# A chain of three transformer blocks: next slab split by two engines, gating by groups, operands made earlier, roots and masks moved

### What is the reference?

```python
x = first_block(x, ...)    # pair attention, then a gated layer: u * (w_s @ v + b_s); each followed by a gated FFN
x = second_block(x, ...)   # recurrence over 8 chunks of 64 tokens, 16 heads:
                           #   keys / sqrt(sum k^2), decays exp(+-0.606 l), output centred, / sqrt(var + eps); then an FFN
x = third_block(x, ...)    # h = rmsnorm(x); proj = h @ w_in; i_pre, f_pre = small columns of proj
                           # mlstm: dmat = exp(log_d - m_t), causal; sqk = (q k^T) * dmat
                           #        h = (sqk @ v) / max(|sum(sqk)|, exp(-m_t))
                           # differential attention; x + mixed @ w_out; conv FFN: x + hidden @ w_down
```

### What does the change do?

Ahead of a projection whose predecessor has a tail, the next slab is cast in halves by ScalarE and subtracted in halves by VectorE, before the takes of the third and of the fourth tile. The slabs of the second half of the columns go through the rows in reversed order, and ScalarE's tails of tiles 5 to 7 wait for slab 4 and no longer for the last. In the mLSTM stage GpSimd adds the causal mask, and the factors of two row blocks are made together. In the recurrence the exponentials come at the first level, a small logarithm is issued at the second, the variance moves from the third to the second, and both logarithms and both roots are made at the third. The first operands of the first attention are made by the projection before it. The gated layer mixes and gates by groups of columns over all four token tiles. The small loads of the third block are issued inside its first projection.

```diff
+            def ahead_part(half):
+
+                words = nxt["words"]
+                return slice(half * words // 2, (half + 1) * words // 2)
+
+            def cast_ahead(act, half):
+
+                slot, part = nxt["s0"], ahead_part(half)
+                used = len([j for j in range(n) if slot_of(j) == slot])
+                act.wait_ge(weights_here[slot].sem, weights_here[slot].done(g["dmas"] * used + nxt["dmas"] - 1))
+                act.activation(ring_hi[:, slot, part], ring[:, slot, part], ACT.Copy).then_inc(early_hi.sem, 1)
+
+            def low_ahead(dve, half):
+
+                slot, part = nxt["s0"], ahead_part(half)
+                dve.wait_ge(early_hi.sem, early_hi.done(half))
+                last = dve.tensor_tensor(ring_cut[:, slot, part], ring[:, slot, part], ring_hi[:, slot, part].bitcast(F32), ALU.subtract)
+                if half == 1:
+                    last.then_inc(cut.sem, 1)
...
+                if split_ahead:
+                    take(n - 1, at_two=lambda: low_ahead(dve, 0), at_three=lambda: low_ahead(dve, 1))
+                else:
+                    take(n - 1, at_two=(lambda: cut_ahead(dve)) if cut_next else None)
                 if tail:
                     tail_on_dve(dve, DT - 1, tail)
...
                 if tail:
                     for t in range(DT):
                         if t >= late_from:
-                            act.wait_ge(tile_done.sem, tile_done.done(cum[n] - 1))
+                            act.wait_ge(tile_done.sem, tile_done.done(cum[late_slab + 1] - 1))
+                        if split_ahead and t in (DT - 3, DT - 2):
+                            cast_ahead(act, t - (DT - 3))
                         tail_on_act(act, t, tail, both)
                 if act_tail:
-                    act_tail(act)
+                    if cast_in_tail:
+                        act_tail(act, cast_ahead)
+                    else:
+                        act_tail(act)
 
             with nc.Block() as block:
                 @block.sync
...
             starts = [sum(chunks[:c]) for c in range(len(chunks))]
-            g = listed([plain(w, chunks[c], c0, 512, starts[c]) for c0 in range(0, cols, 512) for c in range(len(chunks))])
+            there = list(range(len(chunks)))
+            order = there + there[::-1]
+            g = listed([plain(w, chunks[c], j // len(chunks) * 512, 512, starts[c]) for j, c in enumerate(order)])
             g["words"] = chunks[0] * 512
-            g["kts"] = lambda j: (starts[j % len(chunks)], chunks[j % len(chunks)])
+            g["kts"] = lambda j: (starts[order[j]], chunks[order[j]])
             g["group"] = len(chunks)
...
                             dve.wait_ge(exped.sem, exped.freed(i * ST + u, 2))
-                            if i == 3 and u == 0:
-                                dve.wait_ge(mp["last_rows"].sem, mp["last_rows"].done(0))
-                            own = rows[i][u][:, u * P:(u + 1) * P]
-                            dve.tensor_tensor(own, own, tri[:], ALU.add)
-                            dve.drain()
+                            dve.wait_ge(pool_did.sem, pool_did.done(i * ST + u))
                             dve.tensor_reduce(negmax[:, b:b + 1], rows[i][u], AX, ALU.max, negate=True)
...
-                        def finish(i, u):
-                            c = slice(u, u + 1)
+                        def two_factors(c):
                             dve.scalar_tensor_tensor(absden[:, c], den[:, c], -1.0, den[:, c], ALU.mult, ALU.max)
                             dve.drain()
                             dve.tensor_tensor(absden[:, c], absden[:, c], floor[:, c], ALU.max)
                             dve.drain()
                             dve.reciprocal(absden[:, c], absden[:, c])
                             dve.drain()
+
+                        def finish(i, u):
+                            c = slice(u, u + 1)
                             dve.wait_ge(mixed.sem, mixed.done(i * ST + u))
                             dve.tensor_scalar(o_tok[:, u, bass.ds(i * MHD, MHD)], o_ps[u % 2][:, 0:MHD], absden[:, c], None, ALU.mult).then_inc(outdone.sem, 1)
 
...
                                     finish(i, u - 2)
                                 ahead(peak, i, u, last)
                                 ahead(weigh, i, u, last, by=1)
+                                if u % 2 == 0:
+                                    two_factors(slice(u, u + 2))
...
+                    @block.gpsimd
+                    def _(pool):
+                        pool.wait_ge(mp["rows"].sem, mp["rows"].done(0))
+                        for i in range(4):
+                            if i == 3:
+                                pool.wait_ge(mp["last_rows"].sem, mp["last_rows"].done(0))
+                            for u in range(ST):
+                                own = rows[i][u][:, u * P:(u + 1) * P]
+                                pool.tensor_tensor(own, own, tri[:], ALU.add).then_inc(pool_did.sem, 1)
+
...
-                                if l == 1 and more:
-                                    key_norm(T + 1)
-                                if l == 2 and t >= 0:
-                                    variance(t)
+                                if l == 1:
+                                    if more:
+                                        key_norm(T + 1)
+                                    if t >= 0:
+                                        variance(t)
...
+                        def log_table():
+                            act.activation(r_col[:, 0:1], ones[:, 0:1], ACT.Ln)
+
+                        def key_logs(t):
                             until(act, "ss", t)
                             act.activation(nrm, nrm, ACT.Ln)
-                            act.drain()
+
+                        def key_roots():
                             act.activation(nrm, nrm, ACT.Exp, scale=-0.5).then_inc(rk["rn"].sem, 1)
...
                                 if l == 0 and more:
                                     squares_of_keys(T + 1)
+                                    decay_factors(T + 1)
+                                    growth(T + 1)
                                 if l == 1:
+                                    log_table()
                                     if t >= 0:
                                         square_of_y(t)
+                                if l == 2:
                                     if more:
-                                        decay_factors(T + 1)
-                                if l == 2 and more:
-                                    growth(T + 1)
-                                    key_roots(T + 1)
-                                if l == 3 and t >= 0:
-                                    roots(t)
+                                        key_logs(T + 1)
+                                    if t >= 0:
+                                        logs(t)
+                                    act.drain()
+                                    if more:
+                                        key_roots()
+                                    if t >= 0:
+                                        roots()
                             if not new:
                                 square_of_y(t)
-                                roots(t)
+                                logs(t)
+                                act.drain()
+                                roots()
 
...
+                    if j == 9:
+                        act.drain()
+                        act.wait_ge(tile_done.sem, tile_done.done(4 * 8))
+                        ops_b["act"](act, 0, 0)
+                        act.wait_ge(dve_took.sem, dve_took.done(4 * 5 + 1 + 1))
+                        ops_b["act"](act, 0, 1)
...
+                    if j == 9:
+                        for n in range(2):
+                            ops_b["dve"](dve, 0, n)
...
-                           c_qkv[:, 0:4, :], c_hi_f[:, 0:4, :], c_qkv[:, 4:6, :], beneath=bands_in, act_extra=first_on_act, dve_extra=first_on_dve)
+                           c_qkv[:, 0:4, :], c_hi_f[:, 0:4, :], c_qkv[:, 4:6, :], staged_first=True, beneath=bands_in, act_extra=first_on_act, dve_extra=first_on_dve)
...
+                def mixed_of(g):
+
+                    return bank[4 + g // 2][:, g % 2 * ST * HD:(g % 2 + 1) * ST * HD].rearrange("p (t c) -> p t c", t=ST)
+
                 def mix_and_turn(pe):
                     pe.wait_ge(dve_took.sem, dve_took.done(7))
-                    for t in range(ST):
-                        until(pe, "vn", t)
-                        for g in range(8):
-                            last = nc.tensor.matmul(bank[4 + t][:, g * HD:(g + 1) * HD], w_st[:, g, :], v_c[:, t, g * HD:(g + 1) * HD], start=True, stop=True)
-                        last.then_inc(mg["mixed"].sem, 1)
+                    until(pe, "vn", ST - 1)
+                    for g in range(8):
```

(85 more changed lines are left out.)

2 lines of the change are left out of this document (removed).

### What does the profiler show before the change?

How to read it: one execution, slowest core, us unless ns; L and a number is a source line. 1 busy time by engine, 2 the same in 40 slices (tenths; PEclk the granted TensorE clock), 3 DMA queues, 4 the chain that set the end, 5 groups by cost and what they waited for, 6 DMA issues and landing times. The chain is left out here.

```text
span 3502.9 us, 50304 instructions
## 1 busy us (share of the span) xinstructions
PE 3241.4 (93%) x21126; PEld 2633.7 (75%) x21126; DVE 2014.5 (58%) x2604; ACT 908.2 (26%) x1609; POOL 472.0 (13%) x353
## 2 busy tenths in 40 slices
PE   7998999999899998999878879999989689899998
PEld 6776788778678876888568867888868568688786
DVE  6567444533744554899756664334455666688734
ACT  2146101111512321222443341221110650200104
POOL 1000111000125532000144521000110000100001
PEclk9999999999999998999989999999999799999998
DMA  3220322234135542322100012222223102222222
GB/s 136 65 67 25 96 96 90 84 112 118 22 130 185 183 139 96 105 99 87 50 30 3 4 51 97 72 96 96 96 74 119 53 25 95 74 96 96 75 99 72
DMA packets 210398, 298.57 MB, mean 85 GB/s; under 512 B 32802, under 2 KB 111278, under 8 KB 210062
## 3 DMA queue, kind: packets, MB, share of 16 engines
q1 hardware_dynamic: 210190, 295.59, 25.4%
HBM read 291.25 MB, written 4.32 MB: 84 GB/s over the span
## 5 line engine op out<-in xcount | busy, mean ns | idle before, releaser
L460 PE MATMUL bank<-h_hi_cut,ring_hi_cut 128*128 128x512 f32 x1928 | 761.2, 395 | 37.7 <-PEq L728 12.7
L460 PE MATMUL bank<-h_hi_cut,ring_cut 128*128 128x512 f32 x1928 | 754.9, 392 | 0.0
L460 PE MATMUL bank<-h_cut,ring_hi_cut 128*128 128x512 f32 x1832 | 718.0, 392 | 0.0
L513 DVE CAST ring_hi_cut<-ring 128x4096 fp32r<-128x4096 f32 (+5 forms) x97 | 197.8, 2039 | 647.6 <-DMA ring<-in_ffn_w_gu 140.5
L460 PEld LDWEIGHTS bank<-h_hi_cut,ring_hi_cut 128*128 128x128 f32 x1928 | 364.1, 189 | 118.8 <-issue 29.4
L460 PEld LDWEIGHTS bank<-h_hi_cut,ring_cut 128*128 128x128 f32 x1928 | 364.1, 189 | 78.0
L460 PEld LDWEIGHTS bank<-h_cut,ring_hi_cut 128*128 128x128 f32 x1832 | 346.3, 189 | 74.7 <-issue 2.2
L515 DVE TENSOR_TENSOR ring_cut<-ring,ring_hi_cut 128x4096 fp32r<-128x4096 f32 (+5 forms) x97 | 379.7, 3914 | 7.3
L460 PE MATMUL bank<-hidden_cut,ring_hi_cut 128*128 128x512 f32 x848 | 325.1, 396 | 0.0
L335 POOL TENSOR_TENSOR work<-work 128x512 f32<-128x512 f32 x35 | 52.7, 1505 | 1351.1 <-ACT work L319 1350.9
L460 PEld LDWEIGHTS bank<-hidden_cut,ring_hi_cut 128*128 128x128 f32 x848 | 160.1, 189 | 39.5 <-issue 1.2
(11 more groups left out here) (621 smaller groups left out, 5697.9 us busy)
## 6 DMA issues: line engine op xcount, KB each, us to landing
ring<-in_ffn_w_gu SPq DMA_DIRECT2D x44, 1024.0 KB, 6.7
ring<-in_w_in SPq DMA_DIRECT2D x21, 2048.0 KB, 7.8
ada_w<-in_ada_w SPq DMA_DIRECT2D x12, 2048.0 KB, 8.1
ring<-in_w_up SPq DMA_DIRECT2D x22, 1024.0 KB, 6.5
ring<-in_w_ff_in SPq DMA_DIRECT2D x8, 2048.0 KB, 8.3
ring<-in_w_ff_out SPq DMA_DIRECT2D x8, 2048.0 KB, 8.0
ring<-in_ffn_w_down SPq DMA_DIRECT2D x8, 1536.0 KB, 6.7
ring<-in_w_out SPq DMA_DIRECT2D x6, 2048.0 KB, 8.1
```

The source lines that it names most:

```text
L460: last = nc.tensor.matmul(to, lhs, rhs, start=st and q == 0, stop=sp_ and q == len(parts) - 1)
L513: dve.tensor_copy(high, whole)
```

### What were the times without the change?

| what | value |
|---|---|
| time, median of 3 | 3504.99 us (3503.19 to 3505.45) |
| the profiled execution's own time | 3505.17 us |
| its span | 3502.9 us |
| TensorE busy | 3241.4 us, 93% |
| VectorE busy | 2014.5 us, 58% |
| ScalarE busy | 908.2 us, 26% |
| GpSimd busy | 472.0 us, 13% |
| mean granted TensorE clock | 0.962 |

### Faster or slower?

Run time went down by 1.3%.

The changed kernel took 3459.9 us (median of 4 runs, 3454.5 to 3466.1) against 3504.1 us for the kernel before on the same chip. The ratio is 0.9869, with a 95% interval of 0.9858 to 0.9881. It is 44 us faster; the forecast was 3464 us, between 3445 and 3484.

The account below looks back on a forecast made before the run. TensorE was taken to bound the kernel, busy 3241 of 3503 us, with only its waits for smaller engines winnable. The terms 11 + 6 + 5 + 2 + 8 + 9 = 41 us gave 3464 us, between 3445 and 3484.

Parts of the forecast that it names:

- the boundaries between projections: Block boundaries between projections: casts on ScalarE, halved subtraction and turned row order win one to two us at each of eight, 11 us.
- the small loads: Wait of 12.7 us behind the small loads: most of it replaced by an ordinary boundary, 6 us less.
- operands made earlier: Operands made inside the projection take away the longest part of a 6.5 us wait, 5 us less.
- gating in fewer operations: Gated layer: the 32 small gating operations become 8, 2 us.
- the mLSTM stage: VectorE sets the pace; mask additions leave it, half the factor operations go: 8 us from 11.7 us of waits and hidden ones.
- the recurrence: Two of four function-table changes per turn go, roots come a level before they are read: 9 us.
- waits a level earlier behind a table load: Recurrence: the variance's wait, set against the gain from fewer table changes and earlier roots in the 9 us term.
- The clock: TensorE's clock: shorter gaps may also leave it up; no size given.
- the hidden ones: mLSTM stage: some hidden waits behind the 11.7 us of waits, counted in the 8 us term.
- six waits of 24.2 us: TensorE's waits at the block boundary between projections, where the eighth tile's work on VectorE and ScalarE is late.
- The way to the other side: Recurrence: VectorE stands for the square, 2 us in eight turns, mask additions late, half the boundary gains lost: 3513 us; slower 0.03.

### Why was the prediction right in sum, and which of its terms were not?

The forecast was 3464 us, as a sum of 11 us at the boundaries between projections, 6 us at the small loads, 5 us for operands made earlier, 2 us for gating in fewer operations, 8 us in the mLSTM stage and 9 us in the recurrence. The kernel took 3459.9 us from 3504.1 us. The sign, the bounding engine and most of the places were right. The main terms were off in both directions. That the sum came within 4 us is in part luck: the recurrence gave 7.8 us more than forecast, 3.5 us of it through the granted clock, and the second block's first FFN projection took 177.7 instead of 180.1 us through the clock alone, while the gated layer and the first operands gave less than forecast.

**The recurrence: forecast 9 us, measured 16.8 us, and this is the main cause of the outcome.** The stage went from 330.1 to 313.3 us, and with its edits alone taken back the kernel took 3480.3 us (ratio to the kernel before 0.9921 against 0.9869, 18 us) and the stage 329.7 us. The recurrence goes in turns of five levels, and between the levels TensorE waits for copies of its results by ScalarE; VectorE and ScalarE do the side work of neighbouring chunks in between. The forecast took the two waits of TensorE there, 8.6 and 7.0 us, and took off more than a third for the variance made earlier. They fell to 4.8 us and to nothing, by 10.8 us together, and the variance cost nothing: the term was too small by that deduction and by the clock, below. The cause is ScalarE's absence: its 1.28 us table loads and the logarithms and exponentials ran between two copies that TensorE needs. Before, 4.73 us passed between the last copy of the third level and the first of the fourth; after, 3.08 us, and TensorE no longer waits there, where it had waited 1.0 us a turn. The other 0.7 us a turn is the wait for a product of VectorE (the bonus), 1.5 us before and 0.8 us after: before, VectorE stood 0.83 us for the second root, behind two more loads of ScalarE. With the four loads a turn put back and every operation at its new level these copies were 5.95 us apart and the stage took 333.2 us. With two loads but the variance a level later it was 5.45 and 331.1 us. With two loads but none of them issued beforehand it was 4.50 and 320.6 us. So fewer loads are needed and are not enough: the load must lie in ScalarE's idle time, and the inputs of what follows it must be there when it comes. The forecast counted the earlier variance as a risk ("waits a level earlier behind a table load"); the run shows that it is a condition of the gain.

**The clock adds to it.** The forecast only named it as possible. Of the 16.8 us, six full turns at 37.19 instead of 35.41 us are 10.7 us; two turns of the kernel before took 38.35 and 39.53 us, 3.5 us more than the others, and in both the granted clock stood at half (1.2 instead of 2.4 GHz) for 6.8 us. These falls returned with the old code at the same turns and were absent in the changed kernel. Other turns of the old code had the same waits of TensorE, 1.0 and 1.5 us, and no fall, so what sets them off is not shown. The remaining 2.6 us are 1.1 us each in the first turn and at the end of the stage, and 0.4 us in one turn.

**The mLSTM stage: forecast 8 us, measured 9.8 us, mechanism right.** TensorE's waits for VectorE that the trace shows fell by 4.7 us (11.7 to 7.0 us), so the hidden ones behind them, which the forecast counted on, were the larger half. VectorE's series from one head to the next fell from 10.6 to 8.0 us. With the causal mask back on VectorE the stage took 45.9 us, so the mask is 4.1 us of it, and 5.7 us are left for the factors made for two row blocks at a time. That fits 24 operations fewer at 0.24 us from start to start. The additions for the mask were expected to be the larger part and are the smaller one: an operation on 128x1 takes VectorE 0.16 us and, with a drain between, about 0.08 us more until the next; one on 128x2 takes the same, and three per row block became three per two. VectorE's timeline, before:

```profile
2742.79 0.16 DVE L1694 SCALAR_TENSOR_TENSOR m_absden<-m_den 128x1 f32<-128x1 f32 x1
2743.03 0.16 DVE L1696 TENSOR_TENSOR m_absden<-m_absden,m_floor 128x1 f32<-128x1 f32 x1
2743.26 0.16 DVE L1698 RECIPROCAL m_absden<-m_absden 128x1 f32<-128x1 f32 x1
```

and after, for two row blocks (128x2) in the same time:

```profile
2702.03 0.16 DVE L1726 SCALAR_TENSOR_TENSOR m_absden<-m_den 128x2 f32<-128x2 f32 x1
2702.26 0.16 DVE L1728 TENSOR_TENSOR m_absden<-m_absden,m_floor 128x2 f32<-128x2 f32 x1
2702.50 0.17 DVE L1730 RECIPROCAL m_absden<-m_absden 128x2 f32<-128x2 f32 x1
```

GpSimd did its 16 additions in 6.6 us, and VectorE waited 0.3 us for them in all.

**The boundaries: forecast 11 us at eight places, measured 9.4 us at three and 1.4 us inside a fourth.** The split of the slab was thought to lie on the end of every projection. Of the six waits of 24.2 us that the forecast named, only the one after the first down projection fell by more than 0.4 us; the other two gains of this size came at boundaries counted in other rows. The split mattered only where VectorE was behind TensorE at the end: at the down projections, whose tiles of five or six rows TensorE makes in 3.5 to 4.2 us, and after the FFN of the second block, whose takes are two operations each. After the first, second and third down projection TensorE's gap fell from 6.5 to 3.6, from 10.6 to 6.7 and from 6.2 to 3.6 us. The boundaries behind the two attention outputs, where VectorE kept up, were 3.6 us and stayed so; the others moved by up to 1.1 us down or up, which no run explains. With the split put back on VectorE alone, the kernel took 3468.3 us (ratio 0.9889, 7 us more, at the edge of what the runs resolve) and the gaps after the first two were 5.8 and 8.2 us. After the first, the takes of VectorE in the changed kernel come as soon as TensorE has a tile, between subtractions of half the length (timeline of VectorE):

```profile
744.59 0.69 DVE L759 TENSOR_TENSOR x<-bank,x 128x512 f32<-128x512 f32 x1 [0.50 <-PE bank L461]
745.20 0.74 DVE L326 SCALAR_TENSOR_TENSOR h_cut<-x,vecs,h_hi_cut 128x512 fp32r<-128x512 f32 x1
745.86 2.29 DVE L548 TENSOR_TENSOR ring_cut<-ring,ring_hi_cut 128x2048 fp32r<-128x2048 f32 x1
748.79 0.69 DVE L759 TENSOR_TENSOR x<-bank,x 128x512 f32<-128x512 f32 x1 [0.65 <-PE bank L461]
```

The last take starts at 748.79 us, when TensorE ends; in the kernel before it started at 751.56 us.

**The gating: forecast 2 us, measured 8.6 us together with the boundary before it, and 5.8 us of that given back.** The wait of 1.8 us that the trace showed was only a part; the 32 small matmuls and 32 small operations of VectorE ended the block late, and TensorE now ends it at 872.1 instead of 880.8 us. But the attention behind it could not start. From the timelines of SyncE and of TensorE in the changed kernel (start, duration, instruction):

```profile
867.29 13.07 SPq L3068 DMA_DIRECT2D ring_hi<-grid_rows  x8
...
881.21 1.22 PE L845 MATMUL bank<-more_operands_cut,h_hi_cut 64*128 64x512 f32 x4 [9.17 <-PEq L671]
```

The issues of eight loads of the bias bands run from 867.29 to 880.36 us, and all engines meet behind them. Before, they ran from 868.94 to 881.61 us and hid under the gating. TensorE's first matmul of the attention moved by 1.9 us only. That the loads are what holds the block is read from the traces and was not tried by a run. Boundary, gating and the attention behind them took 192.3 us before and 189.6 us in the changed kernel, so 2.8 us are left, as much as the shorter boundary alone; in five other traces with the same code up to there they took 188.6 to 192.2 us. The step that failed is that a block's end moves with its last computing step.

**The first operands: forecast 5 us, measured 3.3 us, and between none and 3.3 us by the end of the next attention.** The first attention took 63.8 instead of 67.1 us: the wait of 6.0 us for the operands went, but the boundary between the blocks remained and took 2.7 us, which the forecast left out. The next attention and projection, whose code was not changed, took 107.8 instead of 104.5 us, with falls of the granted clock at 273 and 331 us that the kernel before has not. In the run with the mask on VectorE, which shares this part with the changed kernel, they took 104.5 us. The two stages together took 171.6 us before and in the changed kernel, and 168.3 to 169.9 us in five other traces with the same code there. So the gain is real, and in the changed kernel's trace it went where the clock fell.

**The small loads: forecast 6 us, measured 6.4 us less gap (12.7 to 6.3 us) and 5.6 us in the stage.** Of this the split slab is 1.4 us: without it the gap was 7.7 us.

**The way to the other side.** The forecast feared 2 us in each of eight turns, with VectorE standing for the square behind the table load, and GpSimd's additions late. The square starts 0.24 us after ScalarE is free, when VectorE has its operand ready (1890.14 us), and VectorE goes on to the variance without standing. The 3513 us given for that way does not follow from its terms: 16 us and half of 11 us lead from 3464 to 3485.5 us, and the rest stood without a price.

The Trainium skill, "ScalarE: Activation LUTs", section "What ACT_TABLE_LOAD costs", gives about 1283 ns for a table load, and this case's trace agrees (1.28 us). It adds about 1380 ns of drain to each switch; here the trace does not agree, since at 1888.40 us a load starts 0.02 us after the end of the copy before it, and the logarithm starts at 1889.69 us. The Trainium skill says in the same page's section "Table sets: the hidden batching unit" that a logarithm followed by an exponential needs one load because one set has both; in this kernel each of the two has a load of its own (they start at 1908.46 and 1910.44 us in the kernel before), and the measurement decides. The rule of that section, to batch calls by set, agrees with the run that unbatched them (333.2 against 313.3 us). With the calls batched but the variance late the stage took 331.1 us.

### What carries over to other kernels?

Where one engine serves the busiest one with short copies, measure how long it is away between two of them, and put table loads and other side work into its idle time with their inputs ready; counting operations or loads is not enough. Before making a block's last step shorter, look for the next thing that ends the block, here a series of DMA issues that was hidden under the step. Operations on 128x1 and on 128x2 took VectorE the same 0.16 us, so make such operations for several blocks at a time.

### What did the runs show of the hardware that was not expected?

TensorE's granted clock fell to half in the recurrence at the same turns in both traces of the old code (about 1835 and 1876 us), in six turns of the version with four loads, for 3.4 or 6.8 us each, in one turn of the version with the late variance, and not once within the turns of the changed kernel. What such a fall costs is seen where nothing else differs: the second block's first FFN projection, the same code in all traces, took 177.7 us without one, 179.1 to 179.3 us with one of 3.4 us and 180.1 us with one of 6.8 us. An extra wait of 2.2 us in a turn cost 3.8 us when such a fall of 6.8 us went with it. The four runs of the changed kernel spread over 11.5 us, those of the kernel before over 2.4 us; in the traces of the variants the stages whose code is the same differ by up to 3.8 us, largely with the number and place of such falls, so a single run does not resolve a gain below that.
